# Decoder layers on one core: two semaphore sets, weights of the next layer loaded across the boundary, residual as a matmul

**Trace summary.** One profiled execution on the slowest core, in us unless ns is written; L12 is line 12 of the kernel. 1 busy time (PEld: TensorE's weight loads), 2 busy tenths in 40 slices (PEclk: granted clock), 3 DMA queues, 4 the chain that ended last, 5 costly groups with the idle time before them and its releaser, 6 DMA issues.

```text
span 1939.3 us, 28131 instructions
## 1 busy us (share of the span) xinstructions
PE 1838.0 (95%) x11226; PEld 1016.8 (52%) x11227; DVE 628.5 (32%) x1509; ACT 376.8 (19%) x612; POOL 0.3 (0%) x5
## 2 busy tenths in 40 slices
PE   7999999999999999999579999999999999999994
PEld 6555888754444444443165568886544444444431
DVE  3944212153322222222348442121543222222223
ACT  2024411021111111111120344110211111111110
POOL 0000000000000000000000000000000000000000
PEclk9999999999999999999889999999999999999997
DMA  8433243545999999999274332535469999999991
GB/s 276 154 130 126 92 174 130 217 170 231 390 406 402 403 398 409 406 399 404 83 238 151 125 129 87 189 115 217 186 256 405 400 409 393 401 410 396 405 396 67
DMA packets 118606, 522.41 MB, mean 269 GB/s; under 512 B 9220, under 2 KB 27652, under 8 KB 68424
## 3 DMA queue, kind: packets, MB, share of 16 engines
q1 hardware_dynamic: 118472, 520.54, 68.8%
HBM read 519.47 MB, written 1.05 MB: 268 GB/s over the span
## 4 chain that ended last, share of the span: by engine, by line
PE 90%; DMA 4%; DVE 3%; issue 1%; SPq 1%; ACT 1%; PEldq 1%; PEld 0%; POOLq 0%; DVEq 0%; ACTq 0%
PE ps L1002 22%; PE ps L592 18%; PE ps L600 15%; PE ps L1011 12%; PE ps L982 6%; PE ps L1043 6%; DMA arena<-in_w_in_dram 2%; DMA arena<-in_moe_w_dram 2%; PE ps L723 1%; PE ps L965 1%; PE ps L969 1%; PE ps L746 1%; PE ps L932 1%; PE ps L893 1%; PE ps L1028 1%
## 5 line engine op out<-in xcount | busy, mean ns | idle before, releaser
L1002 PE MATMUL ps<-arena,wide 128*32 128x512 f32 x4096 | 454.0, 595 | 0.0
L1002 PEld LDWEIGHTS ps<-arena,wide 128*32 128x32 f32 x4096 | 134.6, 110 | 306.2 <-issue 306.1
L592 PE MATMUL ps<-wide,arena 128*128 128x256 f32 x1152 | 264.5, 391 | 11.6 <-DMA arena<-in_w_in_dram 11.6
L592 PEld LDWEIGHTS ps<-wide,arena 128*128 128x128 f32 x1152 | 224.3, 196 | 46.3 <-issue 11.0
L1011 PE MATMUL ps<-arena,PT 128*32 128x512 f32 x2048 | 246.2, 598 | 2.0 <-DMA arena<-in_moe_w_dram 2.0
L1783 DVE SCALAR_TENSOR_TENSOR y_slots<-ps,slot_gate,y_slots 128x512 fp32r<-128x512 f32 x128 | 96.0, 750 | 282.3 <-ACT y_slots L1316 282.3
L1043 PE MATMUL ps<-y_slots,pickT 128*128 128x512 f32 x512 | 152.2, 419 | 15.6 <-DVE y_slots L1783 15.6
L1316 ACT ACTIVATE y_slots<-ps,slot_gate 128x512 fp32r<-128x512 f32 x128 | 88.1, 688 | 359.1 <-PE ps L1011 359.1
L600 PE MATMUL ps<-arena,wide 128*128 128x512 f32 (+1 forms) x384 | 156.0, 562 | 0.0
L1773 DVE TENSOR_TENSOR PT<-ps,PT 128x256 f32<-128x256 f32 x64 | 27.2, 425 | 353.6 <-ACT PT L1311 353.6
L1043 PEld LDWEIGHTS ps<-y_slots,pickT 128*128 128x128 f32 x512 | 87.0, 190 | 83.8 <-issue 52.0
(11 more groups left out here) (261 smaller groups left out, 1329.6 us busy)
## 6 DMA issues: line engine op xcount, KB each, us to landing
arena<-in_moe_w_dram SPq DMA_DIRECT2D x384, 1024.0 KB, 11.0
arena<-in_w_in_dram SPq DMA_DIRECT2D x16, 2048.0 KB, 8.1
third<-in_w_in_dram SPq DMA_DIRECT2D x12, 2048.0 KB, 9.0
arena<-in_w_in_dram SPq DMA_DIRECT2D x8, 1024.0 KB, 9.4
arena<-in_ret_w_o_dram SPq DMA_DIRECT2D x4, 2048.0 KB, 10.4
arena<-in_shared_w_dram SPq DMA_DIRECT2D x6, 1024.0 KB, 9.7
arena<-in_conv_w_pw_dram SPq DMA_DIRECT2D x2, 2048.0 KB, 7.8
third<-in_nsa_w_k_dram SPq DMA_DIRECT2D x2, 2048.0 KB, 8.6
```

What stands on the lines that cost most here:

```text
L592: last = pe.matmul(out[:, i * T:(i + 1) * T], w[:, k, c * P:(c + 1) * P], act[:, k, :], start=(k == 0), stop=(k == kc - 1))
L1002: last = pe.matmul(ps[i * SEAT:(i + 1) * SEAT, 6, :], xg[:, p // BATCH % 2, k, s:s + SEAT], w13[:, k, :, :], start=(k == 0), stop=(k == KD ...
```

**Starting point.**

| quantity | value |
|---|---|
| median of 3 runs | 1942.2 us (1938.63 to 1943.65) |
| the profiled execution | 1941.58 us, span 1939.3 us |
| mean granted TensorE clock | 0.978 |
| PE busy | 1838.0 us (95%) |
| DVE busy | 628.5 us (32%) |
| ACT busy | 376.8 us (19%) |
| DMA traffic | 522.41 MB, mean 269 GB/s |
| chain that ended last | PE 90%, DMA 4%, DVE 3% |

**Computes.**

```python
def reference(x, positions, ...):
    for l in range(DEPTH):                                   # DEPTH = 2
        h = hybrid_mixer(x, positions, w_in[l], ...)         # conv + retention + sparse attention, (256, 1024)
        x = layer_norm(DN_ALPHA * x + h, ln1_g[l], ln1_b[l])
        h = moe(x, router_w[l], router_b[l], moe_w1[l], moe_w3[l], moe_w2[l],
                shared_w1[l], shared_w3[l], shared_w2[l])    # 64 experts of width 256, top 8, one shared expert
        x = layer_norm(DN_ALPHA * x + h, ln2_g[l], ln2_b[l])
    return x

def layer_norm(x, g, b):
    mu = jnp.mean(x, -1, keepdims=True)
    var = jnp.mean(jnp.square(x - mu), -1, keepdims=True)
    return (x - mu) * lax.rsqrt(var + LN_EPS) * g + b
```

**Modification.** The semaphores are split into a set for the mixer and routing and a set for the experts. GpSimd clears each set once all four engines have left its part, so the mixer's set is cleared while the expert steps still run, and the barrier at the end of a layer is gone. SyncE's loop over the layers is unrolled. In the next layer it issues the loads into the two `arena` slots after the last step's hidden products and the one into the third slot after the last scatter. ALPHA times x is added into the PSUM banks by four TensorE matmuls per layer with a scaled identity, and VectorE takes statistics and normalizes straight from PSUM, one token tile after the other, with the first halves' statistics taken while the second halves are still being added. The last step writes its two halves to different banks. A single condition stands around the further rounds. At the start, the identity part of the constants and x are loaded first, then the first weights, then the other constants. The output is stored in two halves.

```diff
-        def layer_end(eng, l):
-
-            eng.sem_inc(engine_at_end, 1)
-            eng.wait_ge(layer_open, l + 2)
-            eng.sem_inc(layer_entered, 1)
+        def enter_layer(eng, l):
+            eng.wait_ge(layer_open, l + 1)
+            eng.sem_inc(entered, 1)
+
+        def enter_experts(eng, l):
+            eng.wait_ge(experts_open, l + 1)
+            eng.sem_inc(entered, 1)
...
         def _(sp):
-            sp.dma_start(consts[:, :], a["consts"]).then_inc(boot, 16)
+            sp.dma_start(consts[:, 0:P], a["consts"][:, 0:P]).then_inc(boot, 16)
             sp.dma_start(x[:, :, :], a["x"].rearrange("b (t p) d -> p (b t) d", p=P)).then_inc(boot, 16)
-            sp.wait_ge(layer_open, 1)
-            sp.dma_start(pos_i[:, 0:TT], a["positions"].rearrange("b (t p) -> p (b t)", p=P),
-                         allow_slow_non_contiguous=True).then_inc(boot_dma, 16)
-            ends = a["positions"].rearrange("b (n s) -> (b n) s", s=CS)[1:1 + NCMP, CS - 1:CS]
-            for g in range(NG):
-                sp.dma_start(pos_i[g * NCMP:(g + 1) * NCMP, TT:TT + 1], ends, allow_slow_non_contiguous=True).then_inc(boot_dma, 16)
-            with sp.Fori(0, L) as l:
...
+
+            def load_consts():
+                sp.dma_start(consts[:, P:], a["consts"][:, P:]).then_inc(consts_loaded, 16)
+                sp.dma_start(pos_i[:, 0:TT], a["positions"].rearrange("b (t p) -> p (b t)", p=P),
+                             allow_slow_non_contiguous=True).then_inc(boot_dma, 16)
+                ends = a["positions"].rearrange("b (n s) -> (b n) s", s=CS)[1:1 + NCMP, CS - 1:CS]
+                for g in range(NG):
+                    sp.dma_start(pos_i[g * NCMP:(g + 1) * NCMP, TT:TT + 1], ends, allow_slow_non_contiguous=True) \
+                        .then_inc(boot_dma, 16)
+
+            for l in range(L):
+                enter_layer(sp, l)
...
                 load("ab0")
+                if l == 0:
+                    load_consts()
...
                 for i, n in enumerate(("conv_db", "conv_ln_g", "conv_ln_b")):
-                    sp.dma_start(chan_raw[TAPS + i:TAPS + i + 1, :], a[n][bass.ds(l, 1), :]).then_inc(chan_loaded, 16)
+                    sp.dma_start(chan_raw[TAPS + i:TAPS + i + 1, :], a[n][l:l + 1, :]).then_inc(chan_loaded, 16)
...
                 load("ab1")
+                if l > 0:
+                    sp.wait_ge(scattered, 1)
+                    sp.sem_inc(left_experts, 1)
                 load("nq")
+                sp.wait_ge(x_ready, TT * (l + 1))
                 for i, n in enumerate(("ln1_g", "ln1_b", "ln2_g", "ln2_b")):
-                    sp.dma_start(norm[:, i, :], a[n][bass.ds(l, 1), :].to_broadcast([P, D])).then_inc(norm_loaded, 16)
+                    sp.dma_start(norm[:, i, :], a[n][l:l + 1, :].to_broadcast([P, D])).then_inc(norm_loaded, 16)
...
                     .then_inc(router_loaded, 16)
-                sp.dma_start(router_b[:, :], a["router_b"][bass.ds(l, 1), :].to_broadcast([P, NE])) \
+                sp.dma_start(router_b[:, :], a["router_b"][l:l + 1, :].to_broadcast([P, NE])) \
...
                 sp.wait_ge(order_ready, 1)
+                sp.sem_inc(left_layer, 1)
...
                 for p in range(PAIRS):
+                    if p == 6:
+                        sp.wait_ge(listed_ready, 1)
+                        wanted = rounds_wanted(sp)
...
                         next_up(v)
-                    if p > 0:
+                    if p > 0 and freed_by(p - 1):
...
                             next_down(v)
-                sp.wait_ge(pair_used, PAIRS + 1)
-
-                sp.wait_ge(listed_ready, 1)
...
-                further_rounds(sp, load_more)
-                layer_end(sp, l)
-            sp.dma_start(out.rearrange("b (t p) d -> p (b t) d", p=P), x[:, :, :]).then_inc(stored, 16)
-            sp.wait_ge(stored, 16)
+                with sp.If(wanted > 0):
+                    sp.wait_ge(pair_used, PAIRS + 1)
+                    further_rounds(sp, wanted, load_more)
+                    sp.wait_ge(experts_done, 1)
+
+            sp.sem_inc(left_experts, 1)
+            for t in range(TT):
+                sp.wait_ge(x_ready, TT * L + t + 1)
+                sp.dma_start(out[0, t * P:(t + 1) * P, :], x[:, t, :]).then_inc(stored, 16)
+            sp.wait_ge(stored, 16 * TT)
...
             pool.sem_inc(layer_open, 1)
+            pool.sem_inc(experts_open, 1)
+            pool.sem_inc(x_ready, TT)
...
-                pool.wait_ge(engine_at_end, 4 * l + 4)
-                pool.sem_inc(all_at_end, 1)
+                pool.wait_ge(left_layer, 4 * l + 4)
+                pool.sem_inc(cleared, 1)
...
+
+                pool.wait_ge(left_experts, 4 * l + 4)
+                pool.sem_inc(cleared, 1)
+                pool.sem_clear(range(expert_numbers[0], expert_numbers[-1] + 1))
+                pool.sem_inc(experts_open, 1)
...
             pe.wait_ge(boot, 32)
-            pe.wait_ge(layer_open, 1)
             with pe.Fori(0, L) as l:
-                for t in range(TT):
+                enter_layer(pe, l)
+                for t in range(TT):
+                    pe.wait_ge(x_ready, l * TT + (t + 1))
+                    pe.sem_inc(entered, 1)
...
+                def residual(t, h, first=False):
+
+                    pe.matmul(ps[:, 2 * t + h, :], const("alpha_ident"), x[:, t, h * BANK:(h + 1) * BANK], start=first,
+                              stop=True, skip_group_check=True)
+
+                pe.wait_ge(consts_loaded, 16)
+                residual(0, 0, True)
...
                     for t in range(TT):
-                        for part in range(2):
-                            last = pe.matmul(ps[:, 2 * t + h, :], pickT[:, m % 4, t * P:(t + 1) * P], y_slots[:, part, :],
-                                             start=False, stop=True, skip_group_check=True)
+                        last = scatter_tokens(m, h, t, y_slots)
...
+
+                def scatter_tokens(m, h, t, slots):
+                    for part in range(2):
+                        last = pe.matmul(ps[:, 2 * t + h, :], pickT[:, m % 4, t * P:(t + 1) * P], slots[:, part, :],
+                                         start=False, stop=True, skip_group_check=True)
+                    return last
+
+                def last_step(p, prev):
+                    pe.wait_ge(hT_ready, p)
+                    for r, _ in STEPS[p - 1]:
+                        down_ready(pe, NTH_LOAD[r])
+                    step_down(p - 1, 0).then_inc(y0_done, 1)
+                    step_down(p - 1, 1, 5).then_inc(pair_used, 1)
+                    pe.wait_ge(y0_ready, p)
+                    scatter(prev, 0).then_inc(half_scattered, 1)
+                    pe.wait_ge(y1_ready, p)
+                    scatter_tokens(prev, 1, 0, last_slots).then_inc(half_scattered, 1)
+                    scatter_tokens(prev, 1, 1, last_slots).then_inc(scattered, 1)
...
                     nxt, prev = (m + 1) % (2 * BATCH), (m - 1) % (2 * BATCH)
+                    if not has(0):
+                        last_step(p, prev)
+                        return
+                    if p == 1:
+                        residual(1, 1)
...
                         step_down(p - 1, 0).then_inc(y0_done, 1)
-                    if has(0):
-                        pe.wait_ge(xg_ready, p + (2 - m % BATCH))
-                        for r, _ in STEPS[p]:
-                            up_ready(pe, NTH_LOAD[r])
-                        step_up(p)
+                    pe.wait_ge(xg_ready, p + (2 - m % BATCH))
+                    for r, _ in STEPS[p]:
+                        up_ready(pe, NTH_LOAD[r])
+                    step_up(p)
...
                 turn_picks(0, 0, pick[:, 0, :, 0:2, :])
+                residual(0, 1)
+                residual(1, 0)
                 pe.wait_ge(xg_dve, 2)
+                pe.sem_inc(left_layer, 1)
...
                 pe.wait_ge(listed_ready, 1)
-                further_rounds(pe, pair_round)
-                pe.wait_ge(scattered, 1)
-                pe.sem_inc(experts_done, 1)
-                pe.wait_ge(experts_done, 1)
-                layer_end(pe, l)
+                wanted = rounds_wanted(pe)
+                with pe.If(wanted > 0):
+                    further_rounds(pe, wanted, pair_round)
+                    pe.sem_inc(experts_done, 1)
+                pe.sem_inc(left_experts, 1)
...
         def _(act):
-            act.wait_ge(layer_open, 1)
             with act.Fori(0, L) as l:
+                enter_layer(act, l)
...
                         act.wait_ge(pair_used, p + 1)
-                        gated_output(m, 1, y1_part)
+                        if has(0):
+                            gated_output(m, 1, y1_part)
+                        else:
+                            gated_output(m, 1, y1_part, last_slots, 5)
+                    if p == PAIRS - 1:
+                        act.activation(root_ahead[:, :], ident[:, 0:1], ACT.Sqrt)
...
```

(152 more changed lines are left out.)

5 lines of the change are left out of this document (2 added, 3 removed).

**Forecast.** The prediction took TensorE to bound both stages, with the change acting where it stands still. Its terms, -21 between the layers, -11 at the end, -4 at the start and +4 for added matmuls, gave -32: 1910 us, range 1900 to 1922.

**Effect.** The kernel now needs 2.2% less time.

The changed kernel takes 1896.8 us (median of 4 runs, 1892.72 to 1898.34) against 1940.41 us (1935.81 to 1943.65) for the kernel before, a ratio of 0.9775 with a 95% interval of 0.9749 to 0.98. Its profiled execution took 1892.72 us with a span of 1890.8 us and a mean granted clock of 0.991.

The account below looks back on a forecast made before the run.

Parts of the forecast that it names:

- 32 us for both: Between the layers and at the end, shorter conditions, norm, load and store were to save 21 us and 11 us.
- The residual matmuls: Eight added TensorE matmuls of 128x512, one of them in a wait, were to cost 4 us in all.
- left the mixer and expert stages as they were: Inside the layers, mixer and expert steps were to stay as they are, with no gain or loss.
- the 0.56 us of the mean per record: Price taken for each of the eight added 128x512 matmuls on TensorE: about 0.56 us.
- Between the layers: Last scatter to first matmul of layer 2: load and barrier leave the path, norm shrinks, first matmul near 963.5, -21 us.
- transposes and copies, about 4 us: Between the layers, after the norm, TensorE transposes x and waits for the copies: about 4 us.
- the 9.33 us of weight load: Between the layers, the load issued some 35 us earlier lands behind the last steps, so its 9.33 us leave the path.
- At the end: After the last step, conditions and norm shrink and half of the store hides behind the second tile's norm: -11 us.
- the 3.39 us of one taken condition: At a layer's end one taken condition stays in the path, now on VectorE, still costing 3.39 us.
- At the start: First weights land earlier than 16.35 us because 1.2 MB of constants move behind them: -4 us.
- The way to the other side: Whole kernel: without pauses TensorE is granted 2.5% less clock, costing 46 us and giving 1956 us; slower had chance 0.03.

**Why the prediction was wrong: the idle time was found, the price of work put into waits was not.**

**The cause of the gain.** The change makes the kernel 43.6 us faster in the medians (1940.4 to 1896.8), 48.5 us between the profiled executions. 34.2 of these 48.5 us are TensorE's pauses at the two layer ends: from the last step's output products to the first matmul of layer 2 it takes 24.6 us instead of 42.3, and to the end of the program 16.6 instead of 33.0. Most of it comes from a shorter way to the finished x: between the layers x is ready 13.6 us after these products instead of 27.5, because the last step, TensorE's conditions and the norm take less. That was forecast, 32 us for both. The direction and the main mechanism were right; the time forecast, 1910 us with 1922 as its upper bound and 1900 as its lower, missed by 13 us because of the steps below.

**The residual matmuls: the step that failed most.** The forecast added 4 us for the eight matmuls of ALPHA times x and left the mixer and expert stages as they were. Inside the layers the two traces show 9.5 us less, a miss of 13.5 us. Three of the four matmuls per layer stand beside two waits of 1.9 and 0.9 us and fill them; the fourth stands in the wait for the routing. Put alone into the kernel before, they made it no slower: 1935.3 us against 1938.9, ratio 0.9988 (0.9976 to 1.0001), which is -3.6 us with an interval of -4.7 to +0.2 where +4 was forecast. Moved to places where TensorE has no wait, they made the changed kernel 8.8 us slower (1905.6 us). A part of that is the clock. With the waits open, the 64 matmuls of the first expert step took 9.7 us in place of 7.0, at a granted clock of 0.72, in three of the four layers traced so; with the waits filled they took 7.0 us in all ten layers traced at a clock of 1.00. The Trainium skill says in "TensorE: Matmul & The Clock Gate", Part 1, that "the default state is throttled, and activity releases the throttle"; this case agrees, 1.00 with the gap filled and 0.72 without, and the one layer that stayed at 1.00 with open waits shows that the fall did not follow every such wait.

The price itself was also read wrongly. One 128x512 matmul of the program in float32 leaves two matmul records: the eight are 16 records in the trace, and two of them take 1.82 us in the chain. One costs 0.9 us and not the 0.56 us of the mean per record. Out of the waits the eight would have cost 7 us, not 4.

**What the layers gave back.** 3.2 of the 9.5 us lie in that one place in layer 1. About 1.9 us are four matmul records of the shared expert per layer that took 3.36 and 2.48 us before and 1.98 after. With the residual matmuls alone in the kernel before, both were gone too, so these 5.1 us are theirs in the traces. Which of the four matmuls of a layer speeds up the shared expert wasn't isolated. 2.0 us are two waits of TensorE for expert weights, which the trace of the kernel before has and that of the changed kernel has not:

```profile
PE ps L1011 <- DMA arena<-in_moe_w_dram: 2.0, 2, 1.2
```

Such waits, at other places and 0.6 to 0.9 us in total, stand in four of the five other traces, so at least a part of the 2.0 us is chance of the execution. Some 1.5 us are the first 32 matmuls of layer 2, which took 8.62 us at a granted clock of 0.83 before and 7.15 at 1.00 after. The length of the pause in front of them doesn't explain that: with the loads held back the pause was as short and they took 8.53 us. Their cause and the last 0.9 us stay open.

**Between the layers: 21 us forecast, 17.8 measured.** Two errors work against each other here. The norm between the layers ended 13.6 us after the last products, and 17 were forecast, since VectorE passes its condition in 0.1 to 0.7 us and not in 3.39. But "transposes and copies, about 4 us" became 11.0: x is ready at 945.7 us, the transposes begin at 952.1 and the first matmul comes at 956.7. The reason is TensorE's code. With its layer loop written out, the transposes began 12.8 us after the last products instead of 19.9. The kernel took 1893.3 us, which isn't clear of the changed kernel's 1896.8; most of what was gained was lost again, as the next 32 matmuls ran at a granted clock of 0.70 and took 10.1 us in place of 7.2. The Trainium skill says in "Runtime: NRT & Kernel Launch", Instruction fetch mechanics: "Branching breaks sequential prefetch." The traces agree: behind the branch back the transposes began 10.0 us after the first token tile of x was ready, and 2.8 us after it without the branch. And the early loads make that wait longer. With the loads held back until x was ready, the transposes came 1.9 us behind x instead of 6.3, the weights then cost a wait of 4.5 us, and the kernel took 1897.3 us, the same time within the noise. So the 9.33 us of weight load that the forecast took off the path were not gained by loading early: about half came back as waiting for code, and the rest is covered by the transposes that run beside a late load.

**At the end: 11 us forecast, 16.4 measured.** The gains are 2.6 us for the last step, 6.2 us for the conditions, 5.0 us for the norm and 2.5 us for the store, of which 1.2 us is that it now starts as soon as x is ready. The term that was mis-sized is the conditions. The forecast moved the 3.39 us of one taken condition from TensorE to VectorE and so counted 2.7 us for the conditions. These 3.39 us belong to TensorE's own jump; VectorE passed its condition in 0.1 to 0.7 us. Why it is so cheap there wasn't settled. With TensorE's nested conditions put back in front of the norm, the end grew by 6.2 us and the kernel took 1903.3 us, 6.5 us more.

**At the start: 4 us forecast, 4.8 measured.** The first weights landed at 12.4 us instead of 16.4.

**The way to the other side did not happen.** With shorter pauses TensorE might have been granted less clock over the whole kernel. The mean granted clock rose from 0.978 to 0.991 instead, and PE's busy time fell by 2.0 us with eight matmuls more.

What was isolated by a run is the place of the residual matmuls, the conditions, the early loads and TensorE's code. The gains of the norm straight from PSUM, of the last step's second bank, of the missing barrier and of the earlier store in halves are read from the two traces alone, and so are the totals of the stages, each from one execution of a kernel.

**What to carry to other kernels.**

Work that is to be added to the busiest engine should be placed beside one of its short waits: there it cost nothing measurable here, and the lower clock behind the wait was gone. Count its price per matmul of the program, not per record of the trace. A load fetched ahead pays only if it was what ended the wait; look for what ends it next, and count the engine's own code among the candidates after every branch, above all while the queues are full of loads. Take a price from a branch only for the engine that showed it.

**What the runs showed of the hardware.**

- The same taken branch of TensorE, on the same line, took 3.54 us with no load under way and 5.96 us beside weight loads. In the two other kernels that have it in the path (the kernel before, and that with the residual matmuls alone) it took 3.39 to 3.79 us, four times, with no load under way. No run varied the loads alone at that branch, but instruction packets and weights share the DMA engines: from 946 to 948 us of the changed kernel they stand side by side (queue, kind: packets, MB, share of the engines):

```profile
q1 hardware_dynamic: 313, 0.70, 100.1%
q8 instruction: 2, 0.03, 13.5%
q14 instruction: 2, 0.02, 2.4%
```

- ScalarE probably pays for its branch back as well: 6.25 us of issue before its first table load of layer 2, which held up the first matmul once TensorE's own branch was gone. No run took ScalarE's branch away.
- In three of four layers a wait of 1.9 us was followed by 64 matmuls at a granted clock of 0.72, which cost 2.7 us more: a short wait on TensorE can cost more than itself.
